# Decode scores from fp32r halves: three matmuls of high and low parts, with the rotary part stacked to 96 rows

**Profile.** The page is one execution under the profiler, slowest core; times in us unless marked ns, Lnnn a source line. Parts: engine busy times, 40 slices in busy tenths (PEclk is TensorE's granted clock), DMA queues, the critical chain, the costliest instruction groups (busy, mean ns, idle before and its releaser), DMA issues.

```text
span 1503.7 us, 20509 instructions
## 1 busy us (share of the span) xinstructions
PE 1443.2 (96%) x6918; PEld 1141.0 (76%) x6918; DVE 1013.9 (67%) x1151; ACT 804.4 (53%) x870; POOL 33.2 (2%) x68
## 2 busy tenths in 40 slices
PE   5899999989999999979999999999999999999996
PEld 4789989977665555567878878878788788788785
DVE  2534333355353222289989989889899898898896
ACT  2433333244253222156776677777767766777673
POOL 1000000013000000000000000000000000000000
PEclk9899999999889999979999999999999999999998
DMA  8553442310203220659999999999999999999981
GB/s 267 169 168 119 132 154 97 137 68 23 65 21 119 65 63 24 196 182 326 360 320 337 360 306 352 328 324 362 329 322 360 320 337 360 306 352 328 325 290 35
DMA packets 263669, 342.49 MB, mean 228 GB/s; under 512 B 21130, under 2 KB 233434, under 8 KB 263617
## 3 DMA queue, kind: packets, MB, share of 16 engines
q1 hardware_dynamic: 263129, 340.97, 67.8%
q0 software_dynamic: 496, 0.94, 0.2%
HBM read 339.78 MB, written 2.25 MB: 227 GB/s over the span
## 4 chain that ended last, share of the span: by engine, by line
PE 94%; DVE 2%; ACT 2%; issue 1%; POOL 0%; DMA 0%; SPq 0%; ACTq 0%; DVEq 0%; POOLq 0%
PE PS L1378 24%; PE PS L1379 24%; PE PS L1380 24%; PE PS L1651 3%; PE PS L1682 2%; PE PS L1719 2%; PE PS L1773 2%; PE PS L1580 1%; PE PS L1684 1%; PE PS L1831 1%; PE PS L1392 1%; PE PS L1403 1%; PE PS L1544 1%; PE PS L1631 1%; PE PS L1554 1%
## 5 line engine op out<-in xcount | busy, mean ns | idle before, releaser
L878 DVE TENSOR_TENSOR LOW<-RAW,UH 128x2048 fp32r<-128x2048 f32 x275 | 626.6, 2290 | 117.9 <-ACT UH L596 113.0
L596 ACT CAST UH<-RAW 128x2048 fp32r<-128x2048 f32 x275 | 526.3, 1916 | 180.4 <-PE PS L1380 180.3
L1379 PE MATMUL PS<-LOW,XH 128*128 128x512 f32 x704 | 279.3, 397 | 0.0
L1378 PE MATMUL PS<-UH,XH 128*128 128x512 f32 x704 | 278.2, 395 | 0.0
L1380 PE MATMUL PS<-UH,XL 128*128 128x512 f32 x704 | 277.7, 394 | 0.0
L1378 PEld LDWEIGHTS PS<-UH,XH 128*128 128x128 f32 x704 | 132.1, 188 | 37.3 <-DVE LOW L878 4.2
L1380 PEld LDWEIGHTS PS<-UH,XL 128*128 128x128 f32 x704 | 132.2, 188 | 31.3
L1379 PEld LDWEIGHTS PS<-LOW,XH 128*128 128x128 f32 x704 | 132.2, 188 | 30.9
L1378 PE MATMUL PS<-UH,ATH 128*128 128x512 f32 x352 | 144.7, 411 | 1.0 <-DVE ATL L1266 1.0
L1380 PE MATMUL PS<-UH,ATL 128*128 128x512 f32 x352 | 139.2, 396 | 0.0
L1379 PE MATMUL PS<-LOW,ATH 128*128 128x512 f32 x352 | 139.0, 395 | 0.0
(11 more groups left out here) (273 smaller groups left out, 1873.1 us busy)
## 6 DMA issues: line engine op xcount, KB each, us to landing
RAW<-in_moe_w_gate SPq DMA_DIRECT2D x176, 512.0 KB, 4.3
RAW<-in_moe_w_up SPq DMA_DIRECT2D x176, 512.0 KB, 5.5
RAW<-in_moe_w_down SPq DMA_DIRECT2D x176, 512.0 KB, 4.6
PAIR<-in_ffn_w_gate SPq DMA_DIRECT2D x11, 1024.0 KB, 5.4
PAIR<-in_ffn_w_up SPq DMA_DIRECT2D x11, 1024.0 KB, 7.9
RAW<-in_ffn_w_down SPq DMA_DIRECT2D x11, 1024.0 KB, 4.9
CC<-in_cache_ckv SPq DMA_DIRECT2D x64, 128.0 KB, 2.0
WO<-in_mla_w_o SPq DMA_DIRECT2D x1, 4096.0 KB, 12.7
```

Of the source, the lines that this page charges most:

```text
L596: nc.scalar.copy(dst, src).then_inc(unit_high, 1)
L878: V_.tensor_tensor(dst, src, high.bitcast(F32), ALU.subtract).then_inc(unit_low, 1)
L1378: mm(out, wh, xh, start=start, stop=False, skip_group_check=True)
L1379: mm(out, wh, xl, start=False, stop=False, skip_group_check=True)
```

**Timings so far.**

| what | value |
|---|---|
| median time of three runs | 1508.48 us (1504.11 to 1508.52) |
| span of the profiled execution | 1503.7 us |
| PE busy | 1443.2 us, 96% of the span |
| DVE busy | 1013.9 us, 67% |
| ACT busy | 804.4 us, 53% |
| first to last decode score matmul (lines 1682, 1684) | 467.2 to 601.9 us |
| mean granted TensorE clock of the core | 0.976 |

**Computes.**

```python
def mla_attend(q_nope, q_pe, q_pos, k_pos, ckv, kpe, w_uk, w_uv):
    q_lat = jnp.einsum('bqhn,chn->bqhc', q_nope, w_uk)
    s = jnp.einsum('bqhc,btc->bhqt', q_lat, ckv) + jnp.einsum('bqhr,btr->bhqt', q_pe, kpe)
    s = s.astype(jnp.float32) * ATTN_SCALE
    mask = k_pos[None, :] <= q_pos[:, None]
    s = jnp.where(mask[None, None], s, -1e30)
    p = jax.nn.softmax(s, axis=-1).astype(ckv.dtype)
    o_lat = jnp.einsum('bhqt,btc->bqhc', p, ckv)
    return jnp.einsum('bqhc,chv->bqhv', o_lat, w_uv)
...
        past_ckv = cache_ckv[j][page_table].reshape(DB, -1, KV_LORA)   # 8 sequences x 1024 x 256
        past_kpe = cache_kpe[j][page_table].reshape(DB, -1, QK_ROPE)   # 8 sequences x 1024 x 32
        ckv_all = jnp.concatenate([past_ckv, ckv_s], axis=1)
        kpe_all = jnp.concatenate([past_kpe, kpe_s], axis=1)
        ms = mla_attention(qn_s, qp_s, pos_s, ckv_all, kpe_all, ...)
```

**Patch.** The turned keys are no longer kept as fp32: ScalarE copies each block out of PSUM into a high part rounded to fp32r, and VectorE subtracts that from the same bank to get the low part. The absorbed queries (QLH, QLL) and the sample's new keys (NKH, NKL, NKR) are split in the same way. A latent score is high x high + high x low + low x high. The rotary keys are written three times side by side in CC (the two copies by GpSimd), so that one turn gives 96 rows; they become high, low, high against stacked queries high, high, low, and one matmul does all three products. A turn's bank is free when VectorE has done its subtraction; the scores of a batch wait for six of those. Some tiles move to other places.

```diff
-    QLT = get("QLT", [P, 2, NB, H * NS])
-    QPT = get("QPT", [QH, NB, H * NS])
+    QLH = get("QLH", [P, 2, NB, H * NS], F32R)
+    QPS = get("QPS", [3 * ROPE, NB, H * NS], F32R)
+    QLL = [place(f"QLL{c}", [P, NB, H * NS], F32R, off) for c, off in enumerate((SCR_OFF, S7 + 4 * NPG * KC))]
...
+    CTH = [place(f"CTH{i}", [P, 2, PAST], F32R, S2 + 16384 * (1 - i)) for i in range(2)]
+    CTL = [place(f"CTL{i}", [P, 2, PAST], F32R, S2 + 16384 * (1 - i) + 8192) for i in range(2)]
+    CTR = [place(f"CTR{i}", [3 * ROPE, PAST], F32R, off) for i, off in enumerate((S2 + 32768, S5 + 32768))]
...
+        for b in range(NB):
+            pool.wait_ge(kpe_copied, H + b)
+            pool.wait_ge(cache_in[b % 3], 16 * 2 * NPG * (b // 3 + 1))
+            nc.gpsimd.tensor_copy(CC[b % 3][:, :, KL + ROPE:KC].rearrange("p n (i r) -> p n i r", i=2),
+                                  CC[b % 3][:, :, KL:KL + ROPE].unsqueeze(2).to_broadcast([P, NPG, 2, ROPE])).then_inc(kpe_copied, 1)
...
         def cache_out(b, g):
 
             act.wait_ge(d_ct, 6 * b + g + 1)
-            part, half = g // 2, g % 2
-            lo, hi = (NOPE, QH) if part == 2 else (0, P)
-            nc.scalar.copy(CT[b % 2][lo:hi, part, half * 512:half * 512 + 512],
-                           PS[lo:hi, turn_bank("cache", b, g), :]).then_inc(d_cte_act, 1)
-
-        for g in CTE_ACT:
...
+        for n in range(4):
+            c, g = n // 2, n % 2
+            act.wait_ge(ql_mm, n + 1)
+            nc.scalar.copy(QLH[:, c, :, :].rearrange("p b (h s) -> p h b s", h=H)[:, 8 * g:8 * g + 8],
+                           PS[:, 2 + n, :].rearrange("p (h b s) -> p h b s", h=8, b=NB)).then_inc(operand_high, 1)
+        act.wait_ge(qt_dve, H // 2)
+        act.wait_ge(qt_act, H // 2)
+        nc.scalar.copy(QPS[2 * ROPE:3 * ROPE, :, :].rearrange("p b (h s) -> p h b s", h=H),
+                       QTR[NOPE:QH, :, 0:SMP].rearrange("p h (b s) -> p h b s", b=NB)).then_inc(operand_high, 1)
+        act.wait_ge(operand_high, 5)
+        for i in range(2):
+            nc.scalar.copy(QPS[i * ROPE:(i + 1) * ROPE, :, :], QPS[2 * ROPE:3 * ROPE, :, :].bitcast(F32)).then_inc(operand_high, 1)
+        act.wait_ge(lat_e, 9)
+        nc.scalar.copy(NKH[:, :, :], CKT[:, :, 0:SMP]).then_inc(operand_high, 1)
+        for i in (0, 2):
+            nc.scalar.copy(NKR[i * ROPE:(i + 1) * ROPE, :], KPT[NOPE:QH, 0:SMP]).then_inc(operand_high, 1)
+        for g in range(6):
             cache_out(0, g)
...
         for b in range(NB):
             if b + 1 < NB:
-                cache_out(b + 1, 0)
-                cache_out(b + 1, 1)
+                for g in range(3):
+                    cache_out(b + 1, g)
...
+            if b + 1 < NB:
+                cache_out(b + 1, 3)
             act.wait_ge(d_pt, 3 * b + 1)
             nc.scalar.copy(PDT[:, 0:4, :].rearrange("p a q -> p (a q)"), PS[:, turn_bank("probs", b, 0), :]).then_inc(d_ptc_act, 1)
             if b + 1 < NB:
+                cache_out(b + 1, 4)
                 cache_out(b + 1, 5)
...
         dve.wait_ge(qt_act, H // 2)
-        V_.tensor_copy(QPT[NOPE:QH, :, :].rearrange("p b (h s) -> p h b s", h=H),
-                       QTR[NOPE:QH, :, 0:SMP].rearrange("p h (b s) -> p h b s", b=NB)).then_inc(qp_copied, 1)
-
         for n in range(4):
             c, g = n // 2, n % 2
-            dve.wait_ge(ql_mm, n + 1)
-            V_.tensor_copy(QLT[:, c, :, :].rearrange("p b (h s) -> p h b s", h=H)[:, 8 * g:8 * g + 8],
-                           PS[:, 2 + n, :].rearrange("p (h b s) -> p h b s", h=8, b=NB)).then_inc(ql_ev, 1)
+            dve.wait_ge(operand_high, n + 1)
+            if n == 2:
+                dve.wait_ge(ql_mm, 4)
+            V_.tensor_tensor(QLL[c][:, :, :].rearrange("p b (h s) -> p h b s", h=H)[:, 8 * g:8 * g + 8],
+                             PS[:, 2 + n, :].rearrange("p (h b s) -> p h b s", h=8, b=NB),
+                             QLH[:, c, :, :].rearrange("p b (h s) -> p h b s", h=H)[:, 8 * g:8 * g + 8].bitcast(F32),
+                             ALU.subtract).then_inc(ql_ev, 1)
+        dve.wait_ge(operand_high, 7)
+        high = QPS[2 * ROPE:3 * ROPE, :, :].rearrange("p b (h s) -> p h b s", h=H)
+        V_.tensor_tensor(high, QTR[NOPE:QH, :, 0:SMP].rearrange("p h (b s) -> p h b s", b=NB), high.bitcast(F32),
+                         ALU.subtract).then_inc(ql_ev, 1)
+        dve.wait_ge(operand_high, 10)
+        V_.tensor_tensor(NKL[:, :, :], CKT[:, :, 0:SMP], NKH[:, :, :].bitcast(F32), ALU.subtract).then_inc(ql_ev, 1)
+        V_.tensor_tensor(NKR[ROPE:2 * ROPE, :], KPT[NOPE:QH, 0:SMP], NKR[2 * ROPE:3 * ROPE, :].bitcast(F32),
+                         ALU.subtract).then_inc(ql_ev, 1)
 
         def cache_out(b, g):
 
-            dve.wait_ge(d_ct, 6 * b + g + 1)
-            part, half = g // 2, g % 2
-            lo, hi = (NOPE, QH) if part == 2 else (0, P)
-            V_.tensor_copy(CT[b % 2][lo:hi, part, half * 512:half * 512 + 512],
-                           PS[lo:hi, turn_bank("cache", b, g), :]).then_inc(d_cte_dve, 1)
-
-        for g in CTE_DVE:
+            dve.wait_ge(d_cte_act, 6 * b + g + 1)
+            rows = slice(0, P) if g < 4 else slice(ROPE, 2 * ROPE)
+            V_.tensor_tensor(keys_turned(CTL, CTR, b, g)[rows, :], PS[rows, turn_bank("cache", b, g), :], keys_turned(CTH, CTR, b, g)[rows, :].bitcast(F32),
+                             ALU.subtract).then_inc(d_cte_dve, 1)
+
+        for g in range(6):
             cache_out(0, g)
...
             if b + 1 < NB:
-                cache_out(b + 1, 2)
-                cache_out(b + 1, 3)
+                for g in range(4):
+                    cache_out(b + 1, g)
             dve.wait_ge(d_exp, 2 * b + 2)
...
             if b + 1 < NB:
                 cache_out(b + 1, 4)
+                cache_out(b + 1, 5)
...
-            elif g in CTE_ACT:
-                pe.wait_ge(d_cte_act, 3 * b + CTE_ACT.index(g) + 1)
             else:
-                pe.wait_ge(d_cte_dve, 3 * b + CTE_DVE.index(g) + 1)
+                pe.wait_ge(d_cte_dve, 6 * b + g + 1)
 
         def turn_cache(b, g):
 
             part, half = g // 2, g % 2
             if g == 0:
-                pe.wait_ge(cache_in[b % 3], 16 * 2 * NPG * (b // 3 + 1))
+                pe.wait_ge(kpe_copied, H + b + 1)
             wait_for_bank("cache", b, g)
-            c0 = (0, P, KV - QH)[part]
-            rows = QH if part == 2 else P
+            c0 = part * P
+            rows = 3 * ROPE if part == 2 else P
             for i in range(4):
                 ins = nc.tensor.transpose(PS[0:rows, turn_bank("cache", b, g), i * P:(i + 1) * P],
                                           CC[b % 3][:, 4 * half + i, c0:c0 + rows], ident)
...
         for g in range(6):
             turn_cache(0, g)
-        pe.wait_ge(d_cte_dve, 3)
-        pe.wait_ge(d_cte_act, 3)
+        pe.wait_ge(d_cte_dve, 6)
...
         for b in range(NB):
-            pe.wait_ge(d_cte_act, 3 * b + 3)
-            pe.wait_ge(d_cte_dve, 3 * b + 3)
+            pe.wait_ge(d_cte_dve, 6 * b + 6)
+            if b == 0:
+                pe.wait_ge(ql_ev, 7)
             for n in range(3):
                 width = 512 if n < 2 else NS
                 if n == 2 and b >= 2:
                     pe.wait_ge(d_olc, b - 1)
+                here = slice(n * 512, n * 512 + 512) if n < 2 else slice(b * NS, (b + 1) * NS)
+                high, low, rotary = (CTH[b % 2], CTL[b % 2], CTR[b % 2]) if n < 2 else (NKH, NKL, NKR)
                 for c in range(2):
-                    keys = CT[b % 2][:, c, n * 512:(n + 1) * 512] if n < 2 else CKT[:, c, b * NS:(b + 1) * NS]
-                    mm(PS[:, n, 0:width], QLT[:, c, b, :], keys, start=(c == 0), stop=False)
-                keys = CT[b % 2][NOPE:QH, 2, n * 512:(n + 1) * 512] if n < 2 else KPT[NOPE:QH, b * NS:(b + 1) * NS]
-                ins = mm(PS[:, n, 0:width], QPT[NOPE:QH, b, :], keys, start=False, stop=True)
+                    three(PS[:, n, 0:width], QLH[:, c, b, :], QLL[c][:, b, :], high[:, c, here], low[:, c, here], c == 0, False)
+                ins = mm(PS[:, n, 0:width], QPS[:, b, :], rotary[:, here], start=False, stop=True, skip_group_check=True)
             ins.then_inc(d_s, 1)
...
-CTE_ACT, CTE_DVE = (0, 1, 5), (2, 3, 4)
+def keys_turned(latent, rotary, b, g):
+
+    cols = slice(g % 2 * 512, g % 2 * 512 + 512)
+    return latent[b % 2][:, g // 2, cols] if g < 4 else rotary[b % 2][:, cols]
```

More of the change, by code:

```diff
@@ L47 @@
 PAST, PAGE = 1024, 128
+KC = KL + 3 * ROPE
 NPG = PAST // PAGE
@@ L168, in program @@
     G = [place(f"G{i}", [TT, D], F32) for i in range(3)]
+    GQ_OFF = top[0]
     GQ = place("GQ", [TT, QL], F32)
@@ L225, in program @@
     S1 = get.cur[0]
-    get.cur[0] += 4 * KD * PROJ
+    get.cur[0] += 2 * 4 * NPG * KC
     WIN_OFF = A + 4 * (RING * UNIT - KD * PROJ)
@@ L255, in program @@
     OT = place("OT", [P, KD, T], F32, HT_OFF)
-    CC = [place(f"CC{i}", [P, NPG, KV], F32, off) for i, off in enumerate((S1, S1 + 9216, S7))]
```

(35 more changed lines are left out.)

**Predicted.** TensorE was taken to bound the decode stage. Scores -21 us, eviction waits +7, opening +3.5 and clock +1 summed to -9.5 us, so 1499 us, range 1492 to 1506.

**After the run.** The edit saved 1.2% of the run time.

The kernel after takes 1489.63 us, the median of four runs (1486.95 to 1491.61), against 1507.83 us before (1504.11 to 1508.52). The ratio is 0.9879, interval 0.9862 to 0.9896: 18.2 us faster. The profiled execution has a span of 1486.5 us (before 1503.7).

What follows compares the result with a forecast made beforehand.

Steps and rivals of the forecast that it cites:

- TensorE bounds decode: Decode stage: TensorE runs nearly without a gap, so what the scores lose is gained unless evictions make it wait.
- The scores cost 4.2 us a batch, 21 us are saved: Decode score matmuls: 14 full-width fp32r and seven narrow ones take 4.2 us instead of 6.8, saving 21 us in eight batches.
- The seven narrow matmuls: Decode scores of a batch: the narrow fp32r matmuls among the new ones, estimated at some 0.9 us.
- The serial evictions make TensorE wait 1.0 us a batch, 7 us in all: Decode: ScalarE copy then VectorE subtraction per turned block delays exponential and next turns; 1.0 us a batch, 7 in seven.
- The opening costs 3.5 us and the clock 1 us: Ahead of the prompt's attention: query halves, rotary copies and batch 0's evictions add 3.5 us; later clock recovery adds 1.
- The stages behind only shift: Page loads, GpSimd broadcast copy and expert stage: should only shift, with no term in the sum.

**Why the prediction had the direction right and the size wrong.**

The forecast was 1499 us, 9.5 us faster; the change gave 18.2 us (1507.83 to 1489.63, ratio 0.9879). The time lies below the range of 1492 to 1506.

The main cause of the measured gain is that TensorE's decode scores shrink from 6.78 to 4.06 us a batch while TensorE sets the pace of that stage: the stage went from 134.4 to 115.5 us. Undoing only the fp32r matmuls, with all splits, evictions and the 96 rotary rows kept, gave 1504.71 us against 1504.71 of the kernel before, so no gain is left without them: its decode stage was still 4.8 us shorter than before, by the 96 rotary rows, and the longer opening took that back.

Step by step, with times of stages from one trace each:

- **TensorE bounds decode.** Right. With its score matmuls alone made fp32r in the kernel before, the stage fell by 15.2 us, to 119.2, and the kernel to 0.9912 of before.
- **The scores cost 4.2 us a batch, 21 us are saved.** Right in size (4.06 us; 8 x 2.72 = 21.8 us), but the reason given, the pace of the new matmuls, is about two thirds of it. Some 1.9 us a batch is the pace of fp32r: worked out from the steps, eight fp32 instructions of 0.43 us became twelve of 0.23 for the latent products (0.7 us saved), and four became two for the rotary ones (1.3 us). The other 0.8 to 0.9 us is the shape of the rotary matmul: the weights of a 32-row matmul between 128-row ones are not loaded beside the matmul before it, nor are those of the 128-row one behind it, and with 96 rows both are. With the change kept and the rotary matmul cut to 32 rows, the scores took 5.00 us and the stage 122.8 us instead of 115.5. The sum came out because it started from the whole stretch of scores before, pauses included, and counted none in the new one; no term of it is about pauses, so that part was luck. The seven narrow matmuls took 0.70 us and not 0.9. On such pauses the Trainium skill, "TensorEngine Tiling (Array Packing)", section Key Properties, says that changing the tiling mode drains TensorE. If a 32-row matmul counts as another mode than a 128-row one, the traces here agree, with steps of 0.33 and 0.43 us instead of 0.23 at each change between 128 and 32 rows, and none at 96 rows.
- **The serial evictions make TensorE wait 1.0 us a batch, 7 us in all.** This is the step that failed, by size: the term of +7 us measured 2.9. The mechanism is there, but costs 0.38 us a batch: the exponential does start 1.8 us later (3.77 us behind the first turn instead of 1.96), and the output projection's matmuls hide all but 0.08 us of it; the fourth block's subtraction and the later copy of the probabilities cost 0.30. Saved scores less the stage's fall, 21.8 - 18.9, leave 2.9 us for the stage, not 7. The prediction gave no working for its 1.0 us. In the timeline of one batch the fourth block's subtraction ends at 498.13 us, just as TensorE has finished turning the probabilities, so it holds the next turns up by only 0.16 us (they start 0.27 us behind the matmul ahead of them instead of 0.11), and the copy of the probabilities runs beside those turns.
- **The opening costs 3.5 us and the clock 1 us.** Right within the noise. From the last query eviction to the first prompt score it is 9.9 us (406.44 to 416.36), where 10 to 11 were expected. The whole stage went from 15.9 to 19.3 us, but the opening of the kernel before also took 17.8 us in its second trace and 14.5 in the variant with fp32r score matmuls alone. The prompt's attention went from 55.1 to 56.7 us, at a mean granted clock of 0.79 instead of 0.88. With the rotary queries' and new keys' copies moved out of the opening the two stages took 16.9 and 55.8 us.
- **The stages behind only shift.** This term of nothing is the second that failed, by 4.2 us of the profiled pair: routing took 61.0 us instead of 64.2, at a granted clock of 0.86 instead of 0.81, and the experts 836.9 instead of 837.9. The first can't be credited to the change: a second trace of the kernel before gave 62.9 us, and variants of the kernel after 64.0 and 64.2. The second came in all five kernels with the change's layout and in none of the three others, and it too goes with the clock: in the kernel before it falls to 1.2 GHz at 1490.4 us, 1.5 us behind the end of a wait of 2.4 us, where the last of the experts' matmuls have records of 0.63 us instead of 0.40; in the kernel after the same wait stands there and the clock holds until they are done. Why it falls there in one layout and not in the other stays open.

In the profiled pair: decode -18.9, opening +3.4, prompt +1.6, routing -3.2, experts -1.0, ahead of the opening +0.9, together -17.2 us, the difference of the spans. The miss of 8.7 us (18.2 less 9.5) is thus the waits (4.1 us too many), the score term (0.8 too little) and 4.2 us behind decode that were not forecast, less 0.5 us that the opening and the prompt cost above the forecast and 0.9 us ahead of the opening; the last 1.0 us is what the medians differ by more than the profiled pair. With the measured waits, scores, opening and prompt in the sum it gives 1508.5 - 13.9 = 1494.6 us, inside the range. What took the time below it are the few microseconds behind decode, which go with the granted clock and which the runs do not tell from noise: executions of the kernel before on one chip took 1500.99 us at a mean granted clock of 0.980 and 1508.66 us at 0.975.

Decode alone adds up by runs: 134.4 us before; 119.2 with fp32r matmuls only; 122.8 with splits, serial evictions and stacked copies as well, but 32-row rotary matmuls; 115.5 with the 96-row ones. That is -15.2 for the pace, +3.6 for the splitting (2.7 of it waits, the rest 0.11 us a batch in the narrow score matmuls), -7.3 for the stacking.

**What to carry to other kernels.**

An fp32 matmul of 512 columns cost 0.86 us here and three fp32r ones on halves 0.70, so three matmuls for one gain little each; it pays when the splitting runs on engines with slack (0.38 us a batch was seen of it), and most where one stacked matmul does all three products (0.86 to 0.23 us). Look at the idle time of the weight loads where matmuls of different row counts alternate: stacking three 32-row products to 96 rows also removed the pauses, 7.3 us of the decode stage. Before charging a later eviction as a wait, follow it to the instruction that needs it, and see what independent matmuls stand between; and ask what comes next: with 2.3 us less of matmuls a batch, the page loads (16.2 us a batch) took nearly all of it, and with the waits for them the mean granted clock of the stage fell from 1.00 to 0.94.

**What was not expected of the hardware.**

- A 32-row weight load takes as long as a 128-row one (182 and 190 ns) but isn't overlapped with a 128-row matmul: 0.33 us from the last 128-row matmul to the 32-row one, 0.43 us back and 0.34 us to the next, where the step is 0.23 between equal ones. The 32 rows lie on partitions 64 to 95 in all these runs, but such pauses are not bound to that place: after the 8-row matmuls of the new keys, on the first eight partitions, the second score matmul also starts 0.33 us behind the first (487.62 and 487.95 in the trace after). With fp32 matmuls the same cost was 0.93 us a batch (6.78 us with 32 rows, 5.85 with 96). The Trainium skill, "TensorE: Matmul & The Clock Gate", section LDWEIGHTS, has the load time depend on columns and not on rows, and these two durations agree with each other.
- The same routing instructions took 61.0 to 65.4 us in eight traces, at granted clocks of 0.86 to 0.79: 4 us, a quarter of this change's effect, that say nothing about the kernel.
